# Sending and fetching rows of peaks in separate steps of GpSimd's order

### Which function is being tuned?

```python
def encoder_layer(x, ...):
    h = rms_norm(x, attn_norm)
    q_g, k_g, v_g, q_d, k_d, v_d = split(h @ w_in)      # five projection groups in the kernel
    o_g = gqa_attention(axial(norm(q_g)), axial(norm(k_g)), v_g)
    o_d = diff_attention(rope(q_d), rope(k_d), v_d, lam)
    x = x + concat([o_g, rms_norm(o_d)]) @ w_out
    gate, up = split(rms_norm(x, ffn_norm) @ w_gate_up)  # width 2816 each
    return x + (silu(gate) * up) @ w_down
```

### Which lines change?

The helper that sent the row peaks, waited for the write and fetched the row is cut in two. The value peaks are sent between the first two sets of head statistics, and fetched after the next group's first three probe requests. Each fetch of weight peaks in the projection stage stands after the probe requests that follow the send. In the feed-forward part the two halves stay together.

```diff
-            def share_peak(l, g):
+            def send_peak(l, g):
                 e = l * len(GROUPS) + g
                 pool.wait_ge(row_peak_done.sem, row_peak_done.at(l, g))
                 pool.dma_start(peaks[e:e + 1, :].rearrange("o p -> p o"), row_peak[:, :]).then_inc(peak_sent.sem, 16)
+
+            def fetch_peaks(l, g):
+
+                e = l * len(GROUPS) + g
                 pool.wait_ge(peak_sent.sem, (e + 1) * 16)
                 if e >= 2:
                     pool.wait_ge(w_scaled.sem, e - 1)
                 pool.dma_start(all_peaks[:, e % 2, :], row(peaks[e, :])).then_inc(peaks_back[e % 2].sem, 16)
...
                     if g == 0:
                         for i in range(PROBE_BUFS, PROBES):
                             probe_load(l, 0, i)
-
-                pool.wait_ge(kv_peak_done.sem, kv_peak_done.at(l, 0))
-                pool.dma_start(kv_peaks[at(l), :].rearrange("o p -> p o"), kv_peak[:, :]).then_inc(kv_sent.sem, 16)
+                        pool.wait_ge(kv_peak_done.sem, kv_peak_done.at(l, 0))
+                        pool.dma_start(kv_peaks[at(l), :].rearrange("o p -> p o"),
+                                       kv_peak[:, :]).then_inc(kv_sent.sem, 16)
+
+                for i in range(PROBE_BUFS):
+                    probe_load(l, 1, i)
+                send_peak(l, 0)
                 pool.wait_ge(kv_sent.sem, (l + 1) * 16)
                 if l:
                     pool.wait_ge(kv_step.sem, kv_step.at(l - 1, 0))
                 pool.dma_start(kv_all[:, :], row(kv_peaks[l, :])).then_inc(kv_back.sem, 16)
-                for i in range(PROBE_BUFS):
-                    probe_load(l, 1, i)
-                share_peak(l, 0)
                 for i in range(PROBE_BUFS, PROBES):
                     probe_load(l, 1, i)
                 for i in range(PROBE_BUFS):
                     probe_load(l, 2, i)
-                share_peak(l, 1)
+                fetch_peaks(l, 0)
+                send_peak(l, 1)
                 for i in range(PROBE_BUFS, PROBES):
                     probe_load(l, 2, i)
-                share_peak(l, 2)
+                fetch_peaks(l, 1)
+                send_peak(l, 2)
+                fetch_peaks(l, 2)
...
-                    share_peak(l, g)
+                    send_peak(l, g)
+                    fetch_peaks(l, g)
```

### What did one profiled run look like?

One profiled execution on the slowest core, in us unless ns is written; L12 is line 12 of the kernel. 1 busy time (PEld: TensorE's weight loads), 2 busy tenths in 40 slices (PEclk: granted clock), 3 DMA queues, 4 the chain that ended last, 5 costly groups with the idle time before them and its releaser, 6 DMA issues. The chain is left out here.

```text
span 1775.6 us, 26876 instructions
## 1 busy us (share of the span) xinstructions
PE 1694.9 (95%) x10160; PEld 1238.7 (70%) x10160; DVE 1298.7 (73%) x2098; ACT 796.3 (45%) x1702; POOL 360.7 (20%) x526
## 2 busy tenths in 40 slices
PE   7989999999999999999998998999899999999998
PEld 6768667776676767676786776777666757575756
DVE  5667798877777777766655778986877777777564
ACT  4223686645433333334332238764445252525252
POOL 4321346431010101000023214363400101010001
PEclk9999999999999999999999999999999999999999
DMA  6365000102252525222134720002022424252222
GB/s 194 83 187 121 27 14 13 61 24 84 69 169 61 176 64 178 69 77 62 58 101 102 189 78 25 2 25 72 13 72 73 166 73 166 73 166 73 71 84 83
DMA packets 135424, 155.17 MB, mean 87 GB/s; under 512 B 5568, under 2 KB 97856, under 8 KB 135296
## 3 DMA queue, kind: packets, MB, share of 16 engines
q1 hardware_dynamic: 120240, 101.79, 20.1%
q0 software_dynamic: 14624, 50.09, 8.6%
q10 hardware_dynamic: 432, 1.57, 0.2%
HBM read 150.28 MB, written 3.15 MB: 86 GB/s over the span
## 5 line engine op out<-in xcount | busy, mean ns | idle before, releaser
L1940 PE MATMUL bank<-w_hi,hT_hi 128*128 128x512 f32 (+1 forms) x624 | 248.3, 398 | 12.0 <-DVE x L1715 6.9
L1942 PE MATMUL bank<-w_hi,hT_lo 128*128 128x512 f32 (+1 forms) x624 | 236.2, 378 | 0.0
L1941 PE MATMUL bank<-w_lo,hT_hi 128*128 128x512 f32 (+1 forms) x624 | 235.8, 378 | 0.0
L1940 PEld LDWEIGHTS bank<-w_hi,hT_hi 128*128 128x128 f32 x624 | 119.4, 191 | 47.7 <-DVE x L1715 10.5
L1119 ACT ACTIVATE stage<-bank,neg_max 128x512 f32<-128x512 f32 (+1 forms) x192 | 116.4, 614 | 47.4 <-PE bank L2025 40.2
L722 POOL DMA_DIRECT2D probe_f<-in_w_gate_up_dram x48 | 34.3, 715 | 501.9 <-DVE w_lo L1406 293.9
L1942 PEld LDWEIGHTS bank<-w_hi,hT_lo 128*128 128x128 f32 x624 | 119.1, 191 | 22.3
L1941 PEld LDWEIGHTS bank<-w_lo,hT_hi 128*128 128x128 f32 x624 | 119.7, 192 | 17.2
L2267 PE MATMUL bank<-half_hi,w_hi 128*128 128x384 f16 x368 | 120.0, 326 | 2.7 <-ACT stage L1044 2.7
L1566 DVE TENSOR_REDUCE neg_max<-bank 128x2 f32<-128x1024 f32 (+1 forms) x96 | 99.8, 1040 | 28.3 <-PE bank L1942 28.1
L2271 PE MATMUL bank<-half_hi,w_lo 128*128 128x384 f16 x368 | 120.0, 326 | 0.0
(11 more groups left out here) (251 smaller groups left out, 4555.3 us busy)
## 6 DMA issues: line engine op xcount, KB each, us to landing
probe_f<-in_w_gate_up_dram POOLq DMA_DIRECT2D x48, 512.0 KB, 5.8
x_raw<-in_w_gate_up_dram SPq DMA_DIRECT2D x44, 512.0 KB, 4.7
w_raw<-in_w_gate_up_dram SPq DMA_DIRECT2D x44, 512.0 KB, 4.8
w_raw<-in_w_in_dram SPq DMA_DIRECT2D x36, 512.0 KB, 3.8
w_raw<-in_w_down_dram SPq DMA_DIRECT2D x36, 512.0 KB, 4.1
probe_a<-in_w_gate_up_dram POOLq DMA_DIRECT2D x32, 512.0 KB, 7.2
w_raw<-in_w_out_dram SPq DMA_DIRECT2D x16, 512.0 KB, 3.7
probe_a<-in_w_gate_up_dram POOLq DMA_DIRECT2D x16, 256.0 KB, 4.5
```

The lines of the kernel that those rows point to most:

```text
L1940: pe.matmul(out, a_hi, b_hi, start=first, stop=False)
L1941: pe.matmul(out, a_hi, b_lo, start=False, stop=False)
L1942: return pe.matmul(out, a_lo, b_hi, start=False, stop=last)
```

### How long did it take before?

| | before |
|---|---|
| median of 3 runs | 1777.96 us (1776.89 to 1782.36) |
| profiled execution, its time | 1777.52 us |
| its span | 1775.6 us |
| PE (TensorE) busy | 1694.9 us, 95% |
| DVE (VectorE) busy | 1298.7 us, 73% |
| ACT (ScalarE) busy | 796.3 us, 45% |
| POOL (GpSimd) busy | 360.7 us, 20% |
| mean granted clock of TensorE | 0.994 |

### What was expected?

The prediction took TensorE, 95% busy, as the bound. Per layer, 5.2 us of stand plus 2.8 us of slow clock less 0.3 us for the send made 7.7 us, 15.4 us in two: 1762 us, range 1757 to 1769.

### Did it help?

Change in run time: -0.89%.

| | before | after |
|---|---|---|
| median | 1777.43 us (1775.47 to 1782.36, 4 runs) | 1762.3 us (1761.92 to 1765.08, 4 runs) |
| ratio | | 0.9911, 95% interval 0.9893 to 0.9929 |
| span of the profiled execution | 1775.6 us | 1759.9 us |
| PE busy | 1694.9 us | 1690.6 us |
| mean granted clock | 0.994 | 0.997 |

The kernel is 15.1 us faster, 0.9%. Helpers have moved down by up to nine lines, so L722 is still the probe request, while VectorE's L1356 is now L1365, and the transposes at L2187 are L2196.

What follows compares the result with a forecast made beforehand.

Steps and rivals of the forecast that it cites:

- GpSimd's wait for the write holds the requests, and VectorE and TensorE stand behind it: Once per layer: GpSimd holds three probe requests 8.13 us; VectorE stands 8.97 us, TensorE 5.21 us in layer 0.
- The first piece lands 8.3 us after its request, near 89.4 us, just as VectorE asks for it: Next group's first probe piece: requested near 81.1 us, landing near 89.4 us, when VectorE asks for it (89.66 us).
- The requests can go directly behind the statistics, and the landing passes under other work: GpSimd: send ahead of the heads' statistics, probe requests directly behind them; the write lands under other work, VectorE's idle nearly vanishes.
- 5.2 us of stand and 2.8 us of slow clock, less 0.3 us for the send, 7.7 us per layer: Gain per layer: TensorE's stand and its slow stretch removed, less the send's delay of the first statistics; 15.4 us in two.
- The fetches of weight peaks stay off the path: Fetches of weight peaks move too, but ended well before their use and should stay off the path.
- The way to slower, a fetch that arrives late: Last projection: a fetch reaching VectorE late costs 8 us more per layer than is gained, about 1786 us; slower 0.04.

Runs made afterwards that it cites:

- the second write: Changed kernel with the row of value peaks written again, to a row nobody reads, right ahead of the three probe requests; 1770.94 us against 1777.65 us.

### Why was the prediction right?

The main cause: the kernel before sent the values' row of peaks at 81.02 us, just ahead of three requests for weight pieces, waited 8.13 us for that write, and so made VectorE stand 8.97 us in its fixed order, and TensorE behind it, once in each layer. Either thing alone makes VectorE stand: a hold of the requests with no write near (5.02 us, the kernel at 1775.39), or a write right ahead of them with no wait for it (4.50 us, 1770.94). Sending the row 11 us earlier removes both. With that one move alone the kernel took 1758.95 us, ratio 0.9901 (0.9886 to 0.9915); the whole change has 0.9911 (0.9893 to 0.9929).

- *GpSimd's wait for the write holds the requests, and VectorE and TensorE stand behind it.* Right. After the change the first request goes out at 81.51 us instead of 90.31, VectorE stands 0 instead of 8.97 us, and TensorE's stand of 5.2 us is gone in both layers. A hold of 8.4 us put back by spare operations of GpSimd, with no write near, brought the time back to 1775.39 us. This is the half of the mechanism that the prediction had; that a write in flight slows the requests behind it, it did not have.
- *The first piece lands 8.3 us after its request, near 89.4 us, just as VectorE asks for it.* The outcome was right, the duration was not: the three pieces land 4.0 to 5.9 us after their requests. The 8.3 us read from before were not the piece's own: with the same late request but no write ahead of it, the first piece took 5.3 us. In the kernel before, a weight piece that SyncE had requested at 83.0 us, right behind the write, took 11.0 us and was still landing when the first probe piece was requested; how much of the 3 us that made is not shown.
- *The requests can go directly behind the statistics, and the landing passes under other work.* The prediction took two moves as one, the early send and the requests ahead of the wait. They are not alike. With the requests moved alone the pieces took 12.1 to 18.3 us to land, for the write was still in flight; the kernel took 1770.17 us, under half of the gain. With the send moved alone, and the requests left behind the fetch, the kernel took 1758.95 us, so there the order of requests and fetch didn't matter. The prediction did not see that the requests alone would have fallen short; it held because the change has the early send.
- *5.2 us of stand and 2.8 us of slow clock, less 0.3 us for the send, 7.7 us per layer.* Half of the measured gain is 7.6 us, but that the sum came so near is in part luck. Between VectorE's head sums and its maximum of the norm gains, which frame the stage, layer 1 is 9.0 us shorter, VectorE's whole stand, and layer 0 is 8.8 us shorter. The sum left out TensorE's second, smaller stand of 0.94 us, two rows later; with it the terms give 5.2 + 2.8 + 0.9 = 8.9 us. TensorE's waits for these rotations are 3.4 us in the whole kernel (1.7 in each layer) instead of 15.7 (7.9 and 7.8). The 0.3 us for the send is there, smaller: GpSimd's statistics start 0.27 us later against the request before them, and TensorE's waits for the rows that they scale are 0.9 us in each layer instead of 0.7. What brought 8.9 us down to the 7.9 of the profiled span was in no term of the sum: about 2 us of the span are lost again between the two layers' stages (784.2 us between the marks before, 786.2 after). Over all profiled runs that stretch takes 783.6 to 787.3 us, so this isn't put to the change.
- *The fetches of weight peaks stay off the path.* Right: their split alone took 1777.61 us, ratio 1.0 (0.9991 to 1.001), though it removed 22.6 us of GpSimd's waits in layer 0. Added to the early send it gained nothing either: the whole change has 1762.3 us, the value peaks' part of it alone 1758.74.
- *The way to slower, a fetch that arrives late.* It did not come about: no wait of VectorE for a row of peaks shows after the change. The 1786 us forecast for it was mis-added: 8 us more in each of two layers make 16, about 1794 us.

Whether the slow clock of before, which the sum counts with 2.8 us per layer, cost anything of its own is argued, not shown: in the kernel before it lay between the two stands (5.21 and 0.94 us), and TensorE at full clock would have come sooner to the second, where VectorE's rotation was the later one. Behind the hold of GpSimd it came after the last stand, and there it added its 1.7 us in full. No run held the clock up through a stand.

### What carries over to other kernels?

A step that an engine waits for in its program order delays everything behind it, so send a small result as soon as it exists and wait for it where it is used. Look for the wait that ends late on the engine that feeds the busiest one: 8 us of waiting per layer on an engine that is 20% busy were worth 0.9% here, while 22.6 us of other waits of the same engine in one layer were worth nothing. Moving a request ahead of a wait is not enough where the write that was waited for is still in flight: look at how long the transfer itself takes to land.

### What did the runs show of the hardware?

A write of one word from each of 128 partitions to memory (0.5 KB) slowed the transfers of weight pieces near it. Pieces of 512 KB that landed in 4.0 to 5.9 us took 12.1 to 18.3 us when requested right behind such a write, and over seven microseconds 51 GB/s moved instead of 298, with the DMA engines shown as busy in both. It shows in the changed kernel too, where it costs nothing: the fourth probe piece, requested at 91.57 us with a write of weight peaks in flight (sent at 85.76, landed 10.9 us later), took 10.6 us, and VectorE does not wait for it. It is not only the order within GpSimd's queue: the weight pieces that SyncE requests on a queue of its own were slowed too. The piece that SyncE requests near 83 us, right behind the write, took 11.0 us to land in the kernel before, 12.2 with the three requests moved alone and 12.5 with the second write. Without a write there it took 4.9 us in the changed kernel, 4.8 with the early send alone and 3.4 with the hold. Landing of all of SyncE's pieces, w_raw, from 80 to 112 us, in the changed kernel (four pieces) and with the three requests moved alone (three):

```profile
DMA to landing us min/median/max: 3.7/6.0/10.7
```

```profile
DMA to landing us min/median/max: 4.9/12.2/13.7
```

The Trainium skill, DMA: Bandwidth & Descriptors, "Issuing engines are not separate DMA queues", says that requests from GpSimd and SyncE end on the same 16 DMA engines and interleave; with SyncE's piece at 12.2 instead of 4.9 us behind a write of GpSimd's the trace agrees. The same page's "Specifications" name 512 B as the least transfer that reaches line rate. The write's single words of 4 bytes are far below that, and the fall from 298 to 51 GB/s beside them agrees in direction. No run here tells what in the engines takes the time, or whether 512 bytes in one piece would do the same.

TensorE's granted clock fell to 0.50, the lower of its two levels, behind stands of 5.21 us (the kernel before), 4.89 (the requests moved alone), 3.61 (the hold) and 3.34 (the second write, layer 0). Behind another stand of 3.34 us, in layer 1 with the requests moved alone, it stayed at 1.00, as it did behind stands of 0.94 and 1.27 us. So the length of the stand alone did not decide it here.
